# Adding the expert rows onto x with accumulating transfers from GpSimd's queue in the last stage

### Which function is being tuned?

```python
def routed_experts(hf, expert_id, gate, w_gate, w_up, w_down):
    ...
    out = jax.ops.segment_sum(yb * buf_gate[:, None], buf_tok, num_segments=t_tok + 1)
    return out[:t_tok]

def reference(x, ...):
    for l in range(DEPTH):
        ...
        y = hier_moe(h, ...)          # two experts per token, each times its gate
        x = x + g_f * y
    return rmsnorm(x, final_norm_g)
```

### Which lines change?

SyncE no longer loads the second layer's expert rows. Instead GpSimd's queue issues, for four tiles at a time, the first choice of each tile as a transfer that adds onto `x_rows` where it lies, and then the second choice. Each pair of tiles counts on one of two semaphores (tiles 0, 1, 4, 5 and tiles 2, 3, 6, 7), and every group of issues but the first waits for what the same semaphore counted before it. VectorE's two additions per tile are gone in the second layer: it waits for both transfers of the tile's pair and passes the tile on. The first layer keeps its loads and additions.

```diff
+        y_added = [sem(f"y_added{s}") for s in range(2)]
...
         @block.sync
...
-            sp.wait_ge(moe_done, 2)
-            sp.wait_ge(more_done, 2)
-            for t in range(NT):
-                load_y(1, t)
             sp.wait_ge(out_stored, 16 * NT)
...
         @block.gpsimd
...
                 g.sem_inc(moe_done, 1)
+
+            pool.wait_ge(more_done, 2)
+            y_by_choice = y_dram[1].rearrange("(i t p) d -> t i p d", i=2, p=P)
+            for t0 in range(0, NT, YB):
+                for i in range(2):
+                    for t in range(t0, t0 + YB):
+                        if t0 or i:
+                            pool.wait_ge(y_added[t // 2 % 2], 32 * (2 * (t0 // YB) + i))
+                        g.dma_start(xr[:, t, :], y_by_choice[t, i], accum_op=ALU.add).then_inc(y_added[t // 2 % 2], 16)
...
         @block.vector
...
-            def combine(l, t):
-                dve.wait_ge(y_in_loaded[t % YB], 16 * ((l * NT + t) // YB + 1))
+            def row_sums_landed(t):
+                dve.wait_ge(y_added[t // 2 % 2], 32 * (2 * (t // YB) + 2))
+                v.sem_inc(combined, 1)
+
+            def combine(t):
+                dve.wait_ge(y_in_loaded[t % YB], 16 * (t // YB + 1))
                 ch.link(v.tensor_tensor(xr[:, t, :], xr[:, t, :], y_in[t % YB][:, 0, :], ALU.add))
                 v.tensor_tensor(xr[:, t, :], xr[:, t, :], y_in[t % YB][:, 1, :], ALU.add).then_inc(combined, 1)
...
             for k in range(NT + 1):
                 if k < NT:
-                    combine(1, k)
+                    row_sums_landed(k)
```

More of the change, by code:

```diff
@@ L1462, in _ @@
                 if k < NT:
-                    combine(0, k)
+                    combine(k)
                 if 0 <= k - 1 < NT:
```

### What did one profiled run look like?

One profiled execution on the slowest core, in us unless ns is written; L12 is line 12 of the kernel. 1 busy time (PEld: TensorE's weight loads), 2 busy tenths in 40 slices (PEclk: granted clock), 3 DMA queues, 4 the chain that ended last, 5 costly groups with the idle time before them and its releaser, 6 DMA issues. The chain is left out here.

```text
span 1782.9 us, 19980 instructions
## 1 busy us (share of the span) xinstructions
PE 1625.5 (91%) x7819; PEld 1363.0 (76%) x7819; DVE 1504.2 (84%) x1112; ACT 1032.9 (58%) x851; POOL 414.5 (23%) x226
## 2 busy tenths in 40 slices
PE   3999999995999999999999769699999999999980
PEld 3778777885788888888888659578888888888860
DVE  5899966445899999999999567689999999999966
ACT  7511113222777777777777334377777777777742
POOL 2122131113134222222222100104323232323210
PEclk9899999995999999999999969699999999999995
DMA  9799633106999999999999772189999999999947
GB/s 345 234 353 341 223 118 126 41 36 262 343 356 384 376 391 383 393 377 381 391 383 390 282 283 83 51 298 369 383 388 382 391 383 388 380 386 387 388 170 289
DMA packets 125658, 548.68 MB, mean 308 GB/s; under 512 B 24133, under 2 KB 43105, under 8 KB 76409
## 3 DMA queue, kind: packets, MB, share of 16 engines
q1 hardware_dynamic: 92266, 499.09, 73.8%
q0 software_dynamic: 18432, 33.60, 5.0%
q10 hardware_dynamic: 14864, 14.69, 2.4%
HBM read 534.67 MB, written 46.18 MB: 326 GB/s over the span
## 5 line engine op out<-in xcount | busy, mean ns | idle before, releaser
L1347 DVE TENSOR_TENSOR unit_low<-unit,unit_high 128x2048 fp32r<-128x2048 f32 x384 | 855.9, 2282 | 14.4 <-ACT unit_high L930 14.1
L930 ACT ACTIVATE unit_high<-unit 128x2048 fp32r<-128x2048 f32 x384 | 735.4, 1915 | 39.8 <-DMA unit<-in_moe_w_up_dram 15.6
L1656 PE MATMUL ps<-unit_high,block_columns_high 128*128 128x512 f32 x1024 | 407.6, 398 | 10.5 <-DVE block_columns_low L1352 10.5
L1658 PE MATMUL ps<-unit_high,block_columns_low 128*128 128x512 f32 x1024 | 401.6, 392 | 0.0
L1657 PE MATMUL ps<-unit_low,block_columns_high 128*128 128x512 f32 x1024 | 400.8, 391 | 0.0
L734 POOL DMA_INDIRECT expert_rows<-y_out,assignment x64 | 201.6, 3150 | 816.9 <-DVE y_out L1377 804.0
L1656 PEld LDWEIGHTS ps<-unit_high,block_columns_high 128*128 128x128 f32 x1024 | 194.5, 190 | 50.1 <-DVE block_columns_low L1352 11.8
L1658 PEld LDWEIGHTS ps<-unit_high,block_columns_low 128*128 128x128 f32 x1024 | 193.6, 189 | 41.7
L1657 PEld LDWEIGHTS ps<-unit_low,block_columns_high 128*128 128x128 f32 x1024 | 194.1, 190 | 38.5
L1668 PE MATMUL ps<-unit_high,act_columns_high 128*128 128x512 f32 x512 | 206.9, 404 | 9.8 <-DVE unit_low L1347 9.8
L1670 PE MATMUL ps<-unit_high,act_columns_low 128*128 128x512 f32 x512 | 201.9, 394 | 0.0
(11 more groups left out here) (229 smaller groups left out, 1915.9 us busy)
## 6 DMA issues: line engine op xcount, KB each, us to landing
unit<-in_moe_w_gate_dram SPq DMA_DIRECT2D x128, 1024.0 KB, 7.5
unit<-in_moe_w_up_dram SPq DMA_DIRECT2D x128, 1024.0 KB, 7.3
unit<-in_moe_w_down_dram SPq DMA_DIRECT2D x128, 1024.0 KB, 8.3
cond_w<-in_w_ada_dram SPq DMA_DIRECT2D x80, 512.0 KB, 5.7
y_in<-expert_rows SPq DMA_DIRECT2D x16, 1024.0 KB, 7.3
x_rows<-in_x_dram SPq DMA_DIRECT2D x8, 1024.0 KB, 9.9
cond_w<-in_w_ada_dram SPq DMA_DIRECT2D x8, 1024.0 KB, 11.0
in_w<-in_w_in_even_dram ACTq DMA_DIRECT2D x12, 512.0 KB, 8.3
```

What stands on the lines that cost most here:

```text
L930: a.activation(high[k][:, :], raw[i % SLOTS][:, :], ACT.Copy).then_inc(unit_high, 1)
L1347: v.tensor_tensor(low[i % SLOTS][:, :], raw[i % SLOTS][:, :], high[k][:, :].bitcast(F32), ALU.subtract)\
L1656: mm(dst, xT_hi[:, q, :], high[k][:, cols], start=q == 0, stop=False)
L1658: last = mm(dst, xT_lo[:, q, :], high[k][:, cols], start=False, stop=q == KD - 1)
```

### How fast was the old version?

| | |
|---|---|
| median of 3 runs | 1782.04 us |
| profiled execution, its own time | 1784.67 us |
| its span in the trace | 1782.9 us |
| PE busy | 1625.5 us (91%) |
| DVE (VectorE) busy | 1504.2 us (84%) |
| ACT (ScalarE) busy | 1032.9 us (58%) |
| POOL (GpSimd) busy | 414.5 us (23%) |
| last expert row block computed (VectorE, start) | 1736.75 us |
| its scatter | starts at 1738.83 us |
| loads of the expert rows | 1742.91 to 1762.5 us (issue) |
| last scaling on VectorE | starts at 1777.81 us |

### What was predicted before the run?

The prediction took VectorE to bound the last 35 us before the change and the adding transfers after it. Its terms, 1743 + 3 + 43 + 8, gave 1797 us; it predicted 1796 us, range 1780 to 1812 us.

### Faster or slower?

The kernel now needs 0.86% more time.

| | before | after |
|---|---|---|
| median, 5 runs each | 1782.04 us (1780.84 to 1788.92) | 1798.18 us (1796.69 to 1800.40) |
| ratio to before | | 1.0086, 95% interval 1.0064 to 1.0108 |
| span of the profiled execution | 1782.9 us | 1796.3 us |
| DVE busy | 1504.2 us | 1486.1 us |
| last expert's `y_out` on VectorE, start | 1736.75 us | 1734.51 us |

The kernel became 0.9% slower (the ratio is an estimate over all runs and not the quotient of the two medians, which is 1.0091), and its fastest run is slower than the slowest one before. VectorE is busy 18 us less, the sixteen additions alone being 16 x 1.22 = 19.5 us, and the end still came later. The first view is the chain of waits of the changed kernel over its last stage (start us, us, what); it answers to the earlier trace rows.

A forecast was written before the change was run, and what follows sets the result against it.

The forecast's parts named there:

- The sum: Last stage, from 1743 us to the end: 1743 + 3 + 43 + 8 = 1797 us against 1782.9 us, 14 us slower.
- the tail: After the last pair: two squares with roots (3 us), one scaling (1.29 us) and the last store, about 8 us.
- the bound moves from VectorE to the transfers: Last stage: VectorE falls from 3.8 to about 1.5 us per tile, and sixteen 0.5 MB transfers become the bound.
- reading x beside the expert row doubles the engines' time: Adding transfers of the last stage: x is read too, so every row costs double, 43 us instead of 21.4 us.
- issue and waits hide behind the data: GpSimd's queue: four issues per round, 4 us, behind some 10 us of data; one pair issued while another moves.
- all eight loads of expert rows leave together: Kernel before, last stage: eight loads leave at 1742.91 us, the first there 4.94 us later; transfers stay ahead of VectorE.
- 3 us until data flows: Start of the last stage's transfers: about 3 us, from the 4.94 us first load less its 2.7 us of data.
- 43 us of data: Last stage's transfers: 8.39 MB of additions at double the 21.4 us that plain loads at 392 GB/s would take.
- The other side: Last stage: additions at the plain rate, 21.4 us, give 1776 us, or about 1779 us with waiting; chance of faster 0.04.

### Why was the prediction right?

**The cause.** An addition in a transfer keeps the DMA engines busy nearly twice as long per byte as a plain transfer, and the transfers became the bound of the last stage. With the sixteen additions 8.39 MB filled the engines for 43.1 us, at 209 GB/s while they flowed alone; with the same transfers from the same queue, only without the addition, it was 23.2 us (a factor of 1.86), and the kernel took 1782.94 us instead of 1798.18 us. As loads from SyncE's queue the same bytes had taken 21.5 us.

**The sum, stage by stage.** The profiled executions differ ahead of the stage by 2.2 us, which is no effect of the change that these traces show (the last expert's result starts at 1736.75 us before, 1734.51 us after). So the stage is read from there to the end of the span: 46.2 us before, 61.8 us after. Of the 15.6 us between them,

- 0.6 us lies ahead of the first issue (6.2 us before, 6.7 us after);
- 12.4 us lies between the first issue and x complete in all tiles: 33.2 us before, when VectorE at two additions and one scaling per tile set the pace, and 45.6 us after, when the transfers do;
- 2.6 us lies in the tail: 6.8 us from the last addition to the end before, 9.4 us from the last landing after. 1.7 us of it is a matter of program order. VectorE waits for the sums of tile k before it scales tile k-1, so tile 5, complete since 1781.90 us, is scaled only at 1787.22 us, behind the wait for tile 6, and ScalarE stores tile 5 before it squares tile 7. The other 1.0 us is the last store, which ends 4.8 us after the last scaling instead of 3.8 us, with stores of other tiles beside it.

The same order kept tile 3 waiting, which was complete at 1764.17 us, until VectorE was past its wait for tile 4 (start us, us, engine, line, operation; in brackets the idle time before it and what ended it):

```profile
1782.04 0.16 DVE L1498 RECIPROCAL rstd<-root_mean_square 128x1 f32<-128x1 f32 x1 [14.80 <-DMA x_rows<-expert_rows]
```

**The prediction's steps.** It said that the bound moves from VectorE to the transfers. It did: VectorE was busy 11.5 us of the 48 us from 1744 us on, where before it had been busy 30.1 us. It said that reading x beside the expert row doubles the engines' time, 43 us instead of 21.4 us. They were filled for 43.1 us against 21.5 us. Of this 21.6 us the addition alone makes 20 us, the rest comes with the queue. The Trainium skill's rule in "Collectives: The Full Stack", Part 3, that the rate falls by the number of streams read, fits that factor roughly, though it is stated there for a ring between cores and no run here shows what inside the engine takes the time. It said that issue and waits hide behind the data. They do: the DMA share was full through GpSimd's 23.7 us of waiting, and with four of the six waits taken out the kernel took 1797.48 us.

One reading of the kernel before was wrong, without harm: the prediction has all eight loads of expert rows leave together at 1742.91 us. Four left by 1744.37 us, and the other four, which wait for a buffer, between 1753.25 and 1762.45 us. VectorE was busy 3.93 us in each 4 us from 1756 to 1776 us all the same, so the loads did stay ahead.

**What was off in size, and cancelled.** The sum had 46 us from 1743 us to the last landing: 3 us until data flows and 43 us of data. The landing came 45.6 us after the first issue. The start was right: 2.8 us passed until the engines were full, with 0.10 MB moved. The 43 us were not all additions. The other 8.29 MB take 39.7 us at the 209 GB/s of the stretch that holds additions alone; this is less than their 43.1 us of engine time, because the recorded times of packets overlap (a share of 1.06). The stores in the same stretch, 1.34 MB, take 3.3 us at about 400 GB/s. The three terms give 45.8 us by estimate. The sum had put the stores at nothing. Before, they had run beside a VectorE that was slower than the transfers, and cost nothing. After, the pair of transfers that was in flight with the first two stores landed 11.94 us after its last issue, where the three pairs before it took 9.1 to 9.3 us. That the forecast of the data's time came out within 1 us is thus partly luck: additions 3 us faster than forecast, and 3 us of stores left out. In the same way the first issue came 1.7 us earlier than the sum's 1743 us, and the tail was 9.4 us and not 8 us.

**The other side.** The prediction said that if additions ran at the plain rate the time would be 1776 us (its terms give 1775.4), or about 1779 us with some waiting between rounds. The run without the addition took 1782.94 us, ratio to before 0.9994 (0.9981 to 1.0008), so that forecast was 4 to 7 us low. The sum had 24.4 us from the first issue to the last landing, where 30.1 us passed: the engines ran partly dry between rounds (DMA shares of 0.90 and 0.70), and stores ran beside the transfers. The tail was 10.0 us and not 8 us, as the last four tiles were complete within 2.5 us of each other and went through ScalarE one behind the other. So even with additions at no extra cost this staging would only have equalled the kernel before.

**How the cost scales.** With the second choice left out, the eight remaining additions took 21.7 us of the engines, half of 43.1 us, and the kernel 1778.76 us. With sixteen additions of half a row each, it was 25.3 us and the kernel took 1781.55 us in a single execution. The cost goes mostly by bytes, with a smaller part by packets.

**What stays open.** Whether it is the read of x in SBUF or the adding unit in the engine that takes the second half of the time wasn't separated; the runs show only the sum of both. Additions that leave the stores out of their way weren't tried, and neither was an order in which VectorE scales a finished tile before it waits for the next.

### What carries over to other kernels?

Price an addition in a transfer, with rows of 4 KB as here, at 1.9 times the DMA engines' time of a plain one, and ask first which engine bounds the stage. Count the other queues' bytes in the same stretch too; here they were 3.3 us. It pays where the DMA engines have room of that size and the engine that it relieves does not; here VectorE's 19.5 us of additions were bought with 21.6 us more of engines that had been full for half of the stage already (24 of 46 us). A full DMA share with half the usual GB/s is the mark of it in a profile, and waits of the issuing engine under a full share were no cause here.

### What did the runs show of the hardware?

- Additions onto SBUF ran at 204 to 212 GB/s with the DMA share full and no stores beside them. Plain transfers from the same queue reached 353 GB/s at a share of 0.97.
- A wait between rounds was free or costly by the length of the transfers beside it: under additions the share stayed at 1.04 to 1.08, under plain transfers with the same waits it fell to 0.70 in one stretch of 4 us.
- GpSimd also takes longer to issue an addition. A pair of issues, as the timeline gives it (start us, us, engine, line, operation), in the changed kernel and then in the one without the addition:

```profile
1749.53 1.72 POOL L792 DMA_DIRECT2D x_rows<-expert_rows  x2 [4.65 <-DMA x_rows<-expert_rows]
```

```profile
1746.21 1.06 POOL L792 DMA_DIRECT2D x_rows<-expert_rows  x2 [2.89 <-DMA x_rows<-expert_rows]
```

That is 0.86 us against 0.53 us for one. It stayed hidden here behind data that took about 10 us per round of four.
